# A tuned decoder layer: LN sums placed first in their head, modulation tiles reordered and spread, one-pass broadcasts, spare products of ones in TensorE's gaps, two side loads later

**Trace summary.** How to read it: one execution, slowest core, us unless ns; L and a number is a source line. 1 busy time by engine, 2 the same in 40 slices (tenths; PEclk the granted TensorE clock), 3 DMA queues, 4 the chain that set the end, 5 groups by cost and what they waited for, 6 DMA issues and landing times.

```text
span 558.5 us, 10358 instructions; the slowest of 8 cores (554.5 to 558.5 us)
## 1 busy us (share of the span) xinstructions
PE 520.0 (93%) x4264; PEld 497.7 (89%) x4264; DVE 339.7 (61%) x777; ACT 121.5 (22%) x210; POOL 47.2 (8%) x63
## 2 busy tenths in 40 slices
PE   1779989999999998999997999999997999999995
PEld 0459979999999997989996989999997999999995
DVE  2732427988888888799879567576534355431223
ACT  3202326421010101333333143232200100001000
POOL 0000000001020101232282040000000000000000
PEclk9969999999999998999998999999998999999998
DMA  7999999998423324322221123999999999999931
GB/s 218 324 331 325 312 333 336 310 235 69 128 65 88 87 66 109 118 75 76 76 77 38 38 76 111 294 317 326 336 286 333 329 324 325 334 333 307 321 141 39
DMA packets 35455, 116.81 MB, mean 209 GB/s; under 512 B 5840, under 2 KB 7760, under 8 KB 35280
## 3 DMA queue, kind: packets, MB, share of 16 engines
q1 hardware_dynamic: 35408, 116.14, 67.9%
HBM read 114.29 MB, written 1.84 MB: 208 GB/s over the span
## 4 chain that ended last, share of the span: by engine, by line
PE 80%; DMA 9%; DVE 8%; SPq 1%; ACT 1%; issue 1%; DVEq 0%; ACTq 0%
PE Z L610 45%; DMA w_raw<-wall 9%; PE FV L670 5%; PE FV L675 5%; PE FV L671 5%; PE FV L649 4%; PE FV L650 4%; PE FV L651 4%; PE M L712 2%; PE M L722 1%; DVE dec L1214 1%; PE M L708 1%; PE Z L625 1%; DVE w_lo L964 1%; DVE att L1148 1%; SPq L520 1%
## 5 line engine op out<-in xcount | busy, mean ns | idle before, releaser
L610 PE MATMUL Z<-h,w_raw 128*128 128x132 f32 (+1 forms) x1200 | 150.5, 286 | 6.4 <-DMA w_raw<-wall 3.1
L610 PEld LDWEIGHTS Z<-h,w_raw 128*128 128x128 f32 x1200 | 147.5, 194 | 8.1 <-DMA w_raw<-wall 4.1
L1087 DVE SCALAR_TENSOR_TENSOR y<-ext,vec,y 128x162 f32<-128x162 f32 x240 | 75.4, 387 | 0.0
L610 PE MATMUL Z<-h,w_more 128*128 128x132 f32 x528 | 60.6, 276 | 0.0
L610 PEld LDWEIGHTS Z<-h,w_more 128*128 128x128 f32 x528 | 59.9, 190 | 0.0
L670 PE MATMUL FV<-w_hi,hp_hi 128*128 128x256 f32 x224 | 55.3, 285 | 0.0
L671 PE MATMUL FV<-w_hi,hp_lo 128*128 128x256 f32 x224 | 54.9, 283 | 0.0
L649 PE MATMUL FV<-hp_hi,w_hi 128*128 128x448 f32 x128 | 49.7, 388 | 1.0 <-DVE w_lo L964 1.0
L650 PE MATMUL FV<-hp_lo,w_hi 128*128 128x448 f32 x128 | 48.2, 377 | 0.0
L651 PE MATMUL FV<-hp_hi,w_lo 128*128 128x448 f32 x128 | 48.2, 376 | 0.0
L670 PEld LDWEIGHTS FV<-w_hi,hp_hi 128*128 128x128 f32 x224 | 42.9, 192 | 0.8 <-issue 0.8
(11 more groups left out here) (196 smaller groups left out, 689.5 us busy)
## 6 DMA issues: line engine op xcount, KB each, us to landing
w_raw<-wall SPq DMA_DIRECT2D x136, 512.0 KB, 15.6
w_more<-wall SPq DMA_DIRECT2D x60, 512.0 KB, 19.2
xp<-xp_in SPq DMA_DIRECT2D x4, 896.0 KB, 19.3
w_more<-wall SPq DMA_DIRECT2D x5, 384.0 KB, 19.5
w_raw<-wall SPq DMA_DIRECT2D x3, 384.0 KB, 18.1
cbc<-cbc_in SPq DMA_DIRECT2D x1, 1024.0 KB, 16.5
xt<-xt_in SPq DMA_DIRECT2D x1, 648.0 KB, 9.4
x<-xt_in SPq DMA_DIRECT2D x1, 528.0 KB, 20.2
```

Source lines behind the costliest of these rows:

```text
L610: last = mm(out, w[:, kt, :], moving(b, kt), start=kt == 0 and kk == 0, stop=kt == nk - 1 and ends_group(b), skip_group_check=True)
L1087: st.tell(V.scalar_tensor_tensor(out, x, w, out, ALU.mult, ALU.add), conv_step)
```

**Timings so far.**

- time, median of 3 runs: 578.68 us (577.44 to 616.11)
- the profiled execution's own time: 560.32 us
- its span on the slowest core: 558.5 us (cores 554.5 to 558.5)
- TensorE busy: 520.0 us (93%)
- VectorE busy: 339.7 us (61%)
- ScalarE / GpSimd busy: 121.5 / 47.2 us
- DMA moved: 116.81 MB, 209 GB/s over the span
- mean granted TensorE clock, slowest core: 0.969

**Task.**

```
h  = rmsnorm(x) * (1 + sc1) + sh1
z  = h @ w_in + b_in          # q, f, v, og, glu_a, glu_b, gate_a, gate_b
o_a = recurrence(q, f, v) normalised per head * silu(og)
o_b = silu(layernorm(depthwise_conv31(glu_a * sigmoid(glu_b))))
x  = x + g1 * ([sigmoid(gate_a)*o_a, sigmoid(gate_b)*o_b] @ w_out)
h2 = rmsnorm(x) * (1 + sc2) + sh2
x  = x + g2 * ((silu(h2 @ w_g) * (h2 @ w_u)) @ w_ffn_out)
```

**Modification.**

- In head 3 and head 5 the LayerNorm sums (`tile_sum`) run before the split of the next head's weights and before the head's `mv` tile; they ran after both.
- `mv` tiles come in the order SC2, SH2, G2 (it was SH2, SC2, G2); 6 lie in the heads (8 before), 10 among gates and `o` (8 before, gates alone), 8 in the FFN, spread further. Each section's bias is added when its last tile is summed.
- The broadcasts of `rms_pre` and `on` use a transpose in place of a float32 product with the identity.
- TensorE multiplies ones by ones into an unused bank: 4, 3, 4, 4 products ahead of blocks 13 to 16, and 14 ahead of the first FFN block.
- `pm` and `hist` are loaded after block 36 (it was 28), each part of `xp` one block later; what uses them moves with them, the masking of the halo to block V0 - 1.

```diff
-    late = [("mv", s * NJ + j, 0) for s in (SH2, SC2, G2) for j in range(NJ)]
+    late = [("mv", s * NJ + j, 0) for s in (SC2, SH2, G2) for j in range(NJ)]
     for h in range(NJ):
-        order += [late.pop(0), ("f", h, 0)]
-    gates = [(kind, j, 0) for kind in ("og", "ga", "gb") for j in range(NJ)]
-    for n, block in enumerate(gates):
-        order += [block] + ([late.pop(0)] if n % 3 == 1 else [])
-    order += [("o", n, kk) for kk in range(2) for n in range(2)]
-    order += [("o", n, kk) for n in range(2, NJ) for kk in range(2)]
+        order += ([late.pop(0)] if h not in (5, 7) else []) + [("f", h, 0)]
+    own = [(kind, j, 0) for kind in ("og", "ga", "gb") for j in range(NJ)]
+    own += [("o", n, kk) for kk in range(2) for n in range(2)]
+    own += [("o", n, kk) for n in range(2, NJ) for kk in range(2)]
+    for n, block in enumerate(own):
+        order += [block] + ([late.pop(0)] if n in MV_OWN else [])
     for f in range(NF):
-        order += [("g", f, 0), ("u", f, 0)]
-        if f % 2 and late:
-            order += [late.pop(0)]
+        order += [("g", f, 0), ("u", f, 0)] + ([late.pop(0)] if f in MV_FFN else [])
...
+MV_OWN, MV_FFN = (1, 4, 8, 12, 16, 20, 24, 28, 32, 36), (1, 4, 6, 9, 12, 15, 17, 20)
...
-MEAN_PRE_AT = 31
+MEAN_PRE_AT = 32
...
-PRE_LOAD_AT = {20 + 3 * i: i for i in range(NJ // 2)}
+WARM_AT = {2 * NJ - 3: 4, 2 * NJ - 2: 3, 2 * NJ - 1: 4, 2 * NJ: 4, FFN0: 14}
+PRE_LOAD_AT = {21 + 3 * i: i for i in range(NJ // 2)}
...
-                if b == 28:
+                if b == 36:
                     sp.dma_start(pm[:, :], pm_in).then_inc(rest_loaded, 16)
...
-                        last = mm(bank[:, i * P:(i + 1) * P], rs_col[:, c:c + 1].to_broadcast([P, P]), ident[:, :],
-                                  start=True, stop=True)
+                        last = transpose(bank[:, i * P:(i + 1) * P], rs_col[:, c:c + 1].to_broadcast([P, P]), ident[:, :])
...
+            def keep_warm(n):
+                for _ in range(n):
+                    mm(FV[0][:, 0:P], ones[:, :], ones[:, :], start=True, stop=True)
...
             for t in range(NB):
                 kind, j, _ = ORDER[t]
+                keep_warm(WARM_AT.get(t, 0))
...
                 for n in TURN_AT.get(t, []):
                     modulation(n)
+                if t == LN_SUM_AT:
+                    tile_sum(row[:, :], y[:, :, :], ln_summed)
+                if t == LN_VAR_AT:
+                    wait(ln_squared, 1)
+                    tile_sum(row[:, :], ext[:, :, 0:NY], ln_sum2)
                 for b in LOW_AT[t]:
                     low(b)
```

More of the change, by code:

```diff
@@ L263 @@
 H2_PARTS = (slice(0, 2), slice(2, 4), slice(4, 8))
-PRE_LOAD_AT = {20 + 3 * i: i for i in range(NJ // 2)}
-SQUARE_AT = {21 + j + j // 3: j for j in range(NJ)}
-PRE_H_AT = {34 + j + j // 4: j for j in range(NJ)}
+WARM_AT = {2 * NJ - 3: 4, 2 * NJ - 2: 3, 2 * NJ - 1: 4, 2 * NJ: 4, FFN0: 14}
+PRE_LOAD_AT = {21 + 3 * i: i for i in range(NJ // 2)}
+SQUARE_AT = {22 + j + j // 3: j for j in range(NJ)}
+PRE_H_AT = {35 + j + j // 4: j for j in range(NJ)}
 class Steps:
@@ L696, in fill @@
                     for i in range(4 if r == 0 else PT - 4):
-                        last = mm(bank[:, i * P:(i + 1) * P], rs_col[:, 4 * r + i:4 * r + i + 1].to_broadcast([P, P]), ident[:, :],
-                                  start=True, stop=True)
+                        last = transpose(bank[:, i * P:(i + 1) * P], rs_col[:, 4 * r + i:4 * r + i + 1].to_broadcast([P, P]),
+                                         ident[:, :])
                 elif name == "vtok":
@@ L1020, in taken @@
                                                    ALU.add, ALU.mult), sig_used)
[L1021 to L1027, removed]
                 elif kind in ("o", "d"):
@@ L1264, in _ @@
                     modulation(n)
+                if t == LN_SUM_AT:
[3 more added lines that the diff above has]
+                    tile_sum(row[:, :], ext[:, :, 0:NY], ln_sum2)
                 for b in LOW_AT[t]:
                     low(b)
[L1267 to L1271, removed]
                 if t - 1 in MV_NO:
                     column_sums(t - 1)
+                    sec, n = divmod(ORDER[t - 1][1], NJ)
+                    if n == NJ - 1:
+                        with_bias(sec * NJ, NJ)
+                        if sec == SC2:
+                            scales(am2, SC2, V_FFN, slice(0, NJ))
                 if t == 2:
@@ L1304, in _ @@
                 if t == V0 - 1:
+                    wait(rest_loaded, 32)
+                    st.settle()
+                    st.tell(V.tensor_tensor(ext[:, :, 0:HIST], ext[:, :, 0:HIST],
+                                            pm[:, NPRE + 1:].unsqueeze(1).to_broadcast([P, NJ, HIST]), ALU.mult), halo_masked)
                     wait(const_loaded, 48)
@@ L1320, in _ @@
                     conv(CONV_AT.get(t, 0) // 2)
[L1321 to L1325, removed]
                 if t == LN_SILU_AT:
@@ L1409, in _ @@
             for t in range(STEPS):
-                if t == 34:
+                if t == V0 - 4:
                     wait(rest_loaded, 32)
```

**After the run.** Faster: a run takes 1.2% less time than it did.

| | kernel before | changed kernel |
|---|---|---|
| median of 8 runs | 568.83 us (560.13 to 616.11) | 577.43 us (552.97 to 630.37) |
| ratio, executions with no core at a lowered clock | 1 | 0.9877 (95% interval 0.985 to 0.9903) |
| mean span of the undisturbed cores in the profiled execution | 556.8 us | 550.0 us |

The change is faster by 1.2%, about 7 us.

What follows compares the result with a forecast made beforehand. TensorE was taken to bound the kernel where the change acts; 4 + 1 + 1.7 + 2 + 1 + 1.5 = 11 us off 578.7 us gave 568 us, range 549 to 575 us.

Steps and rivals of the forecast that it cites:

- an earlier LayerNorm sum: Head 5: with the sum ahead of the weight split and no modulation tile, TensorE's 4.1 us wait goes; 4 us counted.
- the clock dip behind it: Head 5: the clock that dips after TensorE's pause for the second LayerNorm sum; 1 us more off.
- the other order of the modulation tiles: Modulation tiles: their new order changes nothing by itself, since VectorE has room after the heads; no gain or loss counted.
- One-pass broadcasts: The two broadcasts on the chain, 1.56 and 1.78 us: in one pass half is estimated, 1.7 us off.
- The start: Before the heads: later side loads give back about 2 us, spare products at the low clock 1 us.
- the 2 us given to them: GLU part: TensorE waits 3.1 us for blocks behind side loads; moving those later gives back about 2 us.
- The 1 us given to the 15 products of ones: From 28 to 43 us, clock 0.63: spare products quicken the work, but DMA engines are full; 1 us counted.
- The 14 products ahead of the FFN: After the norm, 13 us ran at 0.88: spare products fit into the wait ahead and should save 1.5 us.
- The fear that the weight ring runs dry: Gates, outputs and FFN: two more blocks, late blocks cost waits and clock dips, some 14 us, ending at 582 us.

**Why the prediction was right in sign and range, and where it missed.**

The change was forecast to save 11 us, mostly in TensorE's waits; it saved 6.9 us (ratio 0.9877, 560 us times 0.0123), within the 2% to which the forecast gave a chance of 0.46, as much as to more. The direction held, and so did the range of 549 to 575 us when the ratio is put on the 578.7 us that it started from (571.6 us). Point by point:

- **Main cause: VectorE got less to do in forget head 5, not an earlier LayerNorm sum.** The forecast gave 4 us for the 4.1 us that TensorE waited there and 1 us for the clock dip behind it; heads 0 to 5 became 4.9 us shorter (93.2 to 88.4 us), so the size held. The reason held by half. The forecast credited two things at once, the sum's new place and the modulation tile that left the head. With the sums moved first in the kernel before, and nothing else, the heads took 93.6 us and TensorE waited the same 4.1 us, for an attention level instead of the sum. With the sums put back behind the weight split in the changed kernel they took 89.4 us. With one modulation tile back in head 5 of the changed kernel they took 92.9 us. The place of the sum is worth nothing that these runs resolve (555.1 against 555.2 us over the timed executions of the kernel before with and without it); the tile, 2.7 us of VectorE's work and the half clock behind the wait it causes, is 4.6 of the 4.9 us.
- **The step that failed: "the other order of the modulation tiles changes nothing by itself, since VectorE has room after the heads".** VectorE had room, but the tiles are also steps in the block order to which the small products are tied. No tile behind the last output-gate block put a gate block ahead of the head norm's mean and left nothing between mean and broadcast: waits of 1.1 and 0.9 us and on some cores a clock dip. The stretch from head 6 to the end of the out-projection grew from 112.4 to 114.4 us; with the third tile behind block 7 in place of 8 it took 111.5 us. This loss of 2.9 us was in no term of the sum, and is the largest part of the miss. With that one number put right the undisturbed cores took 545.2 us, 9.9 us less than the kernel before on the same chip.
- **One-pass broadcasts, forecast 1.7 us:** right. 1.56 us became 0.76 us for the first. The second halves too, 1.78 to 0.87 us, seen where it doesn't start after a wait. The Trainium skill (TensorE: Matmul & The Clock Gate, Terms) has the transpose mode four times faster for float32; in this trace, weight load and product together, a broadcast of one tile went from 0.22 to 0.11 us, a factor of two, and the measurement decides.
- **The start, forecast 3 us besides the broadcast:** mis-sized. The first head begins 2.4 us earlier; less the 0.8 us of the broadcast that leaves 1.6 us (1.9 us on another chip, where the old start gave 216.9 us and the changed one 214.2 us). The later side loads are worth about 2 us (first head at 217.0 us with them back, 214.9 us without the products but with the later loads), which fits the 2 us given to them, though the two kernels differ in the products too. The 1 us given to the 15 products of ones ahead of the GLU part was not found. From 28 to 43 us the eight cores had a clock of 0.79 on the mean without them and 0.83 to 0.91 in five profiles with them (0.68 before the change), so they raise it by little; and the DMA engines are full there (share 1.00), so work done sooner may only wait sooner, which no run shows by itself. The start also varies by over 2 us between profiles, so its parts are known to about a microsecond at best.
- **The 14 products ahead of the FFN, forecast 1.5 us:** right in place and size. FFN and down-projection went from 125.9 to 124.4 us, and to 126.0 us with all products of ones left out. The Trainium skill (TensorE: Matmul & The Clock Gate, Why this matters for your kernels) advises against idle gaps between bursts of matmuls, as they bring the low clock back; this case agrees in direction: with waits of 0.7 and 2.6 us ahead of the FFN, a burst of 0.5 us between them and no products of ones, each of the eight cores ran at half clock behind them; with the products, which left 0.7 us of the second wait, none of the six did.
- **The fear that the weight ring runs dry:** it didn't. From 345 us to the end of the FFN TensorE waited for no block, though the DMA engines moved 322 GB/s at a share of 0.99 from 390 to 425 us.

The sum, by what was measured: heads 4.9, side loads and the rest of the start 1.6, two broadcasts 0.8 and 0.9, the FFN's clock 1.5, less 2.9 in the gates: 6.8 us.

The forecast time of 568 us was built on a first median of 578.7 us; over eight runs the kernel before came to 568.8 us and the changed kernel to 577.4 us, which as it stands is outside the range. Those medians don't compare, as said with the result. What compares is the saving, 1.9% said against 1.2% measured.

**What to carry to other kernels.**

Where an engine waits for another that is behind with its work, moving the awaited instruction forward only renames the wait, unless the engine's next need is met too: look at what it will ask for next, and count the work that stands ahead of all of it. When small products are hung on places in a block order, a change of that order moves them too; check what lies between each producer and its consumer afterwards. Here filler products paid where TensorE was the limit behind the gap (1.6 us ahead of the FFN), and showed nothing where the stream of blocks was full.

**What the runs showed of the hardware.**

- A wait of 4.1 us in head 5 brought the half clock behind it on all eight cores, 3.4 or 6.8 us of it, in each of the three kernels that had it (the kernel before, the same with the sums first, and the changed kernel with the tile back in head 5). Two waits of 1.3 and 1.0 us with a short burst between, ahead of head 0, brought it on some cores and not on others: two of six in the changed kernel, all six with the sums back behind the weight split, with the same waits (and one of the other two cores of that run had none). A dip there costs about 1.5 us (core 4 was 6.9 us on the first stretch of head 0 with it and 5.4 us without), and no part of the change explains it.
- The transposes' weight loads of a whole tile took 137 ns by the median, where those of the float32 products took 190 ns (the same line before and after), while the products were recorded with 272 to 275 ns in both forms. The gain is in the count, 7 instructions for 14, and doesn't show in the duration of one.
